# Two homes for raw expert weights, early table reads, and activations turned inside the next gate product

**Profile.** How to read it: one execution, slowest core, us unless ns; L and a number is a source line. 1 busy time by engine, 2 the same in 40 slices (tenths; PEclk the granted TensorE clock), 3 DMA queues, 4 the chain that set the end, 5 groups by cost and what they waited for, 6 DMA issues and landing times.

```text
span 910.3 us, 14854 instructions
## 1 busy us (share of the span) xinstructions
PE 826.7 (91%) x4221; PEld 688.1 (76%) x4222; DVE 464.4 (51%) x952; ACT 400.3 (44%) x663; POOL 180.0 (20%) x248
## 2 busy tenths in 40 slices
PE   5999998999999999999979999977998999998930
PEld 5899997777777777588868888866776787776720
DVE  6612213424333342345556767676768566667606
ACT  7311114555455564312133434343567466566514
POOL 0127802111101000000000000013343344442220
PEclk9999999999999999999999999989999999999975
DMA  8231110211212121454426232217899899999668
GB/s 313 33 102 46 37 56 24 93 69 71 74 64 92 52 87 69 187 210 144 152 96 239 109 116 94 93 70 260 301 273 371 266 256 299 304 266 344 151 126 335
DMA packets 40272, 144.33 MB, mean 159 GB/s; under 512 B 4704, under 2 KB 5088, under 8 KB 40240
## 3 DMA queue, kind: packets, MB, share of 16 engines
q1 hardware_dynamic: 28096, 100.53, 29.8%
q0 software_dynamic: 7664, 26.61, 13.0%
q10 hardware_dynamic: 4480, 16.78, 5.0%
HBM read 108.75 MB, written 35.16 MB: 158 GB/s over the span
## 4 chain that ended last, share of the span: by engine, by line
PE 79%; DVE 6%; DMA 6%; ACT 4%; issue 4%; DVEq 1%; ACTq 1%; SPq 0%; POOLq 0%
PE bank L444 14%; PE bank L445 13%; PE bank L446 13%; PE bank L730 6%; PE bank L732 5%; PE bank L731 5%; PE bank L638 3%; PE bank L640 3%; PE bank L639 3%; DMA ew_raw<-w_gu 3%; PE bank L537 2%; PE bank L657 2%; PE bank L724 1%; ACT ew_hi L985 1%; PE bank L561 1%
## 5 line engine op out<-in xcount | busy, mean ns | idle before, releaser
L444 PE MATMUL bank<-u_hi,w_hi 128*128 128x512 f32 (+2 forms) x496 | 181.5, 366 | 2.4 <-ACT sig L896 2.3
L445 PE MATMUL bank<-u_lo,w_hi 128*128 128x512 f32 (+2 forms) x496 | 178.6, 360 | 0.0
L446 PE MATMUL bank<-u_hi,w_lo 128*128 128x512 f32 (+2 forms) x496 | 177.5, 358 | 0.0
L1402 DVE TENSOR_TENSOR ew_lo<-ew_raw,ew_hi 128x1024 f32 (+1 forms) x96 | 112.4, 1220 | 40.4 <-ACT ew_hi L985 40.1
L985 ACT ACTIVATE ew_hi<-ew_raw 128x1024 f32 (+1 forms) x96 | 95.8, 1054 | 44.1 <-PE bank L732 30.0
L1090 DVE TENSOR_TENSOR w_lo<-raw,w_hi 128x1024 fp32r<-128x1024 f32 x34 | 48.4, 1423 | 118.1 <-ACT w_hi L802 118.1
L444 PEld LDWEIGHTS bank<-u_hi,w_hi 128*128 128x128 f32 x496 | 93.3, 188 | 13.9 <-issue 3.3
L446 PEld LDWEIGHTS bank<-u_hi,w_lo 128*128 128x128 f32 x496 | 93.4, 188 | 11.0
L445 PEld LDWEIGHTS bank<-u_lo,w_hi 128*128 128x128 f32 x496 | 93.4, 188 | 9.9
L730 PE MATMUL bank<-ew_hi,x_hi 128*128 x192 | 79.5, 414 | 13.7 <-issue 9.3
L1561 POOL COPY idx_s<-idx 128x1 int32 (+1 forms) x24 | 23.6, 982 | 297.0 <-DVE idx L1369 287.0
(11 more groups left out here) (242 smaller groups left out, 1554.4 us busy)
## 6 DMA issues: line engine op xcount, KB each, us to landing
ew_raw<-w_gu SPq DMA_DIRECT2D x64, 512.0 KB, 6.6
raw<-w_seq SPq DMA_DIRECT2D x34, 512.0 KB, 3.3
ew_raw<-w_d SPq DMA_DIRECT2D x32, 512.0 KB, 6.9
sig_scratch<-sig ACTq DMA_DIRECT2D x16, 512.0 KB, 2.6
sig<-sig_scratch ACTq DMA_DIRECT2D x8, 1024.0 KB, 4.9
acc_scratch<-h SPq DMA_DIRECT2D x9, 512.0 KB, 2.6
u_scratch<-u SPq DMA_DIRECT2D x9, 512.0 KB, 2.9
x_in<-x SPq DMA_DIRECT2D x8, 512.0 KB, 6.8
```

The costliest lines, as they stand in the source:

```text
L444: mm(dst, wh, hi[:, cols], start=first, stop=False)
L445: mm(dst, wh, lo[:, cols], start=False, stop=False)
L446: return mm(dst, wl, hi[:, cols], start=False, stop=last_)
L1402: v.tensor_tensor(w[1], ew_raw[:, c, :], w[0].bitcast(F32), ALU.subtract).then_inc(ew_lo_ready, 1)
```

**Timings so far.**

| | us |
|---|---|
| median of 3 executions | 913.93 |
| lowest to highest | 908.09 to 913.94 |
| profiled execution: time, span in the profile | 912.13, 910.3 |
| PE busy, granted clock | 826.7 (91%), 0.969 |
| DVE busy | 464.4 (51%) |
| ACT busy | 400.3 (44%) |
| POOL busy | 180.0 (20%) |

**Computes.**

```python
def _hier_moe(u, w_rg, b_rg, w_re, b_re, w_gate, w_up, w_down):
    t = u.reshape(-1, d)
    g_prob = jax.nn.softmax((t @ w_rg).astype(jnp.float32) + b_rg.astype(jnp.float32), axis=-1)
    g_top, g_idx = lax.top_k(g_prob, 1)
    ...
    e_top, e_idx = lax.top_k(e_sel, TOP_K_INNER)
    e_w = jax.nn.softmax(e_top, axis=-1) * g_top
    expert_id = g_idx * EXPERTS_PER_GROUP + e_idx
    gates = jnp.sum(jax.nn.one_hot(expert_id, N_EXPERTS, dtype=jnp.float32) * e_w[..., None], axis=1)
    hg = jnp.einsum('nd,edf->nef', t, w_gate)
    hu = jnp.einsum('nd,edf->nef', t, w_up)
    h = jax.nn.silu(hg) * hu * gates[:, :, None].astype(t.dtype)
    y = jnp.einsum('nef,efd->nd', h, w_down)
    return y.reshape(b, lp, d)
...
    h = h + mixed @ w_o
    h = h + _hier_moe(_rms_norm(h, ffn_norm_g), w_rg, b_rg, w_re, b_re, w_gate, w_up, w_down)
...
    y = _rms_norm(h, final_norm_g)
```

**Change tried.**

- Raw expert weights have two homes: even experts in the old place (moved up by 2 KB), odd ones at the start of the memory. Block c of an expert is loaded when the low part of block c of the expert two before it is made. The load of expert 1 is issued in the last step of the router's stage, before the last tile's normalized rows are stored.
- The first three high parts of expert 0 are made in the last step of the router's stage. VectorE begins on low parts once GpSimd has passed the waits of its second gather.
- TensorE reads the table for both products of a step at its start. Activations of tile j-1 are turned after the second of eight steps of gate_up of tile j; the second token tile is turned inside the first product. ScalarE copies the down product out ahead of the rounded activations.
- Final norm: ScalarE takes the mean and the root in one instruction, its function table is loaded ahead, and all eight output tiles have their own buffer.
- The router's weights are loaded later, to another place.

```diff
-        w_r = at("w_r", [P, KT, NR], F32, M0 + 32768)
+        w_r = at("w_r", [P, KT, NR], F32, C0 + 13152)
+        assert 13152 + KT * NR * 4 <= 13888
...
-        ew_raw = at("ew_raw", [P, NEC, 1024], F32, M0 + 8192)
+        EVEN = (M0 + 10240) // 4096
+        assert EVEN * 4096 == M0 + 10240 and M0 + 10240 + NEC * 4096 <= C0
+        ew_raw = at("ew_raw", [P, EVEN + NEC, 1024], F32, 0)
-        ew_hi = at("ew_hi", [P, 2 * NEC, 1024], F32R, 57344)
-        ew_lo = at("ew_lo", [P, 2 * NEC, 1024], F32R, 57344 + 49152)
+        HI_AT, LO_AT = 57344 // 4096, (57344 + 49152) // 4096
+        def ew_block(n):
+            return ew_raw[:, ds(n, 1), :].rearrange("p o n -> p (o n)")
...
             load_blocks(2, NPROJ + NGATE + 2)
             sp.wait_ge(att_lo, NCH)
             sp.dma_start(wo_raw[:], A["w_o"].rearrange("k p n -> p k n")).then_inc(wo_in, 16)
-            sp.dma_start(w_r[:], A["w_router"]).then_inc(rest_in, 16)
             sp.dma_start(gffn[:], A["g_ffn"].partition_broadcast(P)).then_inc(rest_in, 16)
             load_blocks(NPROJ + NGATE + 2, NBLK)
+            sp.wait_ge(mixed, KT)
+            sp.dma_start(w_r[:], A["w_router"]).then_inc(rest_in, 16)
             def store_rows(i):
...
                     sp.dma_start(acc_d.ap()[SEQ:SEQ + P, :], h[:, 0, :]).then_inc(h_stored[0], 16)
+                if i == TT - 1:
+                    sp.wait_ge(wo_done, TT)
+                    load_expert(1, 0)
                 sp.wait_ge(u2_ready, i + 1)
...
                     sp.dma_start(u2_d.ap()[SEQ:SEQ + P, :], u2[:, 0, :]).then_inc(u2_stored[0], 16)
-            def load_expert(e, before):
+            def load_expert(e, base, freed=None):
                 for c in range(NEC):
-                    if before is not None:
-                        sp.wait_ge(ew_lo_ready, before * NEC + (c + 1))
+                    if freed is not None:
+                        sp.wait_ge(ew_lo_ready, freed + (c + 1))
+                        sp.wait_ge(ew_in[c], e * 16)
                     src, k = (A["w_gu"], c) if c < GUC else (A["w_d"], c - GUC)
-                    sp.dma_start(ew_raw[:, c, :], src[ds(e, 1)].rearrange("o p (k n) -> p (o k) n", n=1024)[:, k, :]).then_inc(ew_in[c], 16)
+                    sp.dma_start(ew_block(base + c),
+                                 src[ds(e, 1)].rearrange("o p (k n) -> p (o k) n", n=1024)[:, k, :]).then_inc(ew_in[c], 16)
...
                 if i == 1:
                     sp.wait_ge(wo_lo_ready, KT)
-                    load_expert(0, None)
+                    load_expert(0, EVEN)
                 if i >= 1:
                     store_rows(i - 1)
             store_rows(TT - 1)
-            with sp.Fori(1, NE) as e:
-                load_expert(e, e - 1)
+            with sp.Fori(1, NE // 2) as r:
+                load_expert(r * 2, EVEN, r * (2 * NEC) - 2 * NEC)
+                load_expert(r * 2 + 1, 0, r * (2 * NEC) - NEC)
             sp.wait_ge(plan_ready, 1)
...
                 sp.dma_start(h_all[:, i, :], acc_d.ap()[i * P:(i + 1) * P, :]).then_inc(acc_in[i], 16)
             for i in range(TT):
                 sp.wait_ge(out_ready, i + 1)
-                sp.dma_start(out[i], o_sb[:, i % 4, :]).then_inc(out_stored[i % 4], 16)
-            for s in range(4):
-                sp.wait_ge(out_stored[s], 16 * TT // 4)
+                sp.dma_start(out[i], o_sb[:, i, :]).then_inc(out_stored, 16)
+            sp.wait_ge(out_stored, 16 * TT)
...
             def three(dst, hi, lo, slot, cols, first, last_):
-                wh, wl = (w[:, ds(slot * NEC + cols[0], 1), cols[1]].rearrange("p o n -> p (o n)") for w in (ew_hi, ew_lo))
+                wh, wl = (ew_block(slot * NEC + (first_block + cols[0]))[:, cols[1]].bitcast(F32R) for first_block in (HI_AT, LO_AT))
                 mm(dst, hi, wh, start=first, stop=False)
                 mm(dst, hi, wl, start=False, stop=False)
                 return mm(dst, lo, wh, start=False, stop=last_)
-            def gate_up(j, s):
-                before = table(pe, T_EXP, j, NE - 1)
+            def gate_up(j, s, before, at_, between):
                 slot = before % 2
                 pe.wait_ge(x_hi_ready, j + 1)
                 pe.wait_ge(x_lo_ready, j + 1)
...
                         pe.wait_ge(ew_lo_ready, before * NEC + (k // 2 + 1))
                     last = three(bk(2 + s), x_hi[:, s, k, :], x_lo[:, s, k, :], slot,
                                  (k // 2, slice(k % 2 * 2 * DE, (k % 2 + 1) * 2 * DE)), k == 0, k == KT - 1)
+                    if k == at_:
+                        between()
                 last.then_inc(gu_done, 1)
             def turn_h(j, s):
...
                     last = nc.tensor.transpose(bk(4)[:, k * P:(k + 1) * P], he[:, s, k * P:(k + 1) * P], ident)
                 last.then_inc(he_turned, 1)
-            def down(j, s):
-                before = table(pe, T_EXP, j, NE - 1)
+            def down(j, s, before):
                 slot = before % 2
                 pe.wait_ge(h_hi_ready, j + 1)
                 pe.wait_ge(h_lo_ready, j + 1)
...
                 for s in range(2):
                     j = r * 2 + s
-                    gate_up(j, s)
-                    down(j - 1, 1 - s)
+                    e_before, e_now = table(pe, T_EXP, j - 1, NE - 1), table(pe, T_EXP, j, NE - 1)
+                    gate_up(j, s, e_now, 1, lambda: turn_h(j - 1, 1 - s))
+                    down(j - 1, 1 - s, e_before)
                     if not last:
                         turn_x(j + 2, s, r + 1)
-                    turn_h(j, s)
+            e_zero, e_one_ = table(pe, T_EXP, 0, NE - 1), table(pe, T_EXP, 1, NE - 1)
             turn_x(0, 0, 0)
-            gate_up(0, 0)
-            turn_x(1, 1, 0)
-            turn_h(0, 0)
-            gate_up(1, 1)
+            gate_up(0, 0, e_zero, 5, lambda: turn_x(1, 1, 0))
+            gate_up(1, 1, e_one_, 1, lambda: turn_h(0, 0))
             turn_x(2, 0, 1)
-            down(0, 0)
+            down(0, 0, e_zero)
             turn_x(3, 1, 1)
-            turn_h(1, 1)
             with pe.Fori(1, more) as r:
                 expert_pair(r)
             expert_pair(more, last=True)
-            down(more * 2 + 1, 1)
+            e_last = table(pe, T_EXP, more * 2 + 1, NE - 1)
+            turn_h(more * 2 + 1, 1)
+            down(more * 2 + 1, 1, e_last)
...
                     blend(KT - 1, 1, None)
+            def keep_ew_hi(before, j, part):
+                for c in range(*part):
+                    act.wait_ge(ew_in[c], before * 16 + 32)
+                    if c == part[0]:
+                        after(act, gu_done if c == 0 else down_done, j)
+                    out_ = ew_block((before + 1) % 2 * NEC + (HI_AT + c)).bitcast(F32R)
+                    fn(out_, ew_block(before % 2 * EVEN + c), ACT.Copy).then_inc(ew_hi_ready, 1)
             for i in range(TT):
                 act.wait_ge(h_ready, i + 1)
                 act.wait_ge(sumsq, 8 + i)
...
                 fn(h_t[:, i % 2, 0:4, :].rearrange("p k n -> p (k n)"), bk(4), ACT.Copy).then_inc(ht0_ready, 1)
                 act.wait_ge(ms_ready, 4 + i)
                 fn(st[:, 2, i:i + 1], st[:, 1, i:i + 1], ACT.Sqrt).then_inc(rt_ready, 1)
+                if i == TT - 1:
+                    act.wait_ge(wo_done, TT)
+                    keep_ew_hi(-1, 0, (0, 3))
                 act.wait_ge(gate_in, i + 1)
...
                     fn(st[:, 6, 0:1], par[:, 0:1], ACT.Sqrt)
-            def keep_ew_hi(before, j, part):
-                for c in range(*part):
-                    act.wait_ge(ew_in[c], before * 16 + 32)
-                    if c == part[0]:
-                        after(act, gu_done if c == 0 else down_done, j)
-                    out_ = ew_hi[:, ds((before + 1) % 2 * NEC + c, 1), :].rearrange("p o n -> p (o n)")
-                    fn(out_, ew_raw[:, c, :], ACT.Copy).then_inc(ew_hi_ready, 1)
             def keep_xt_hi(j, s):
                 act.wait_ge(x_turned, j + 1)
...
                         split_next(j, SECOND_BLOCKS)
                     if not last:
                         keep_xt_hi(j + 2, s)
+                    keep_y(j - 1, 1 - s, r - 1 + s)
                     keep_ht_hi(j, s)
-                    keep_y(j - 1, 1 - s, r - 1 + s)
-            act.wait_ge(wo_done, TT)
-            keep_ew_hi(-1, 0, (0, 4))
+            keep_ew_hi(-1, 0, (3, 4))
             act.wait_ge(u2_stored[0], 16 * (TT // 2 + 1))
...
             more = act.value_load(texp_i[0:1, T_PAIRS:T_PAIRS + 1], min_val=5, max_val=13) + 2
+            keep_xt_hi(1, 1)
             split_next(0, FIRST_BLOCKS)
             gate_sig(0, 0)
-            keep_xt_hi(1, 1)
+            split_next(0, SECOND_BLOCKS)
             keep_ht_hi(0, 0)
-            split_next(0, SECOND_BLOCKS)
             split_next(1, FIRST_BLOCKS)
...
             keep_xt_hi(3, 1)
+            keep_y(0, 0, 0)
             keep_ht_hi(1, 1)
-            keep_y(0, 0, 0)
             with act.Fori(1, more) as r:
...
```

(33 more changed lines are left out.)

**Estimate beforehand.** TensorE was taken to bound the kernel, with only its idle time and the stage's two ends to win. Gains of 7 + 5 + 1 + 2 = 15 us, cut to 13, gave 913.9 - 13 = 901 us, range 892 to 910.

**After the run.** Slower: a run takes 0.77% more time than it did.

The changed kernel takes 918.33 us in the median of 11 executions (915.73 to 922.82), the kernel before 911.23 us in the median of 11 (908.09 to 915.66). The ratio is 1.0077 with a 95% interval of 1.0054 to 1.0100: the change makes the kernel 0.8% slower, by some 7 us. The profiled execution of the changed kernel took 922.82 us, the slowest of its 11, and that of the kernel before 912.13 us.

The account below looks back on a forecast made before the run.

Parts of the forecast that it names:

- early table reads and the transposes behind the next product's first steps hide about 5 of these 14.9 us: Expert stage: of TensorE's waits, 10.2 us in "issue" and 4.7 us for gated activations, about 5 us would be hidden.
- the 10.2 us of "issue": TensorE's waits under that label at the first product, in 14 places, in the kernel before.
- The loads: 7 of 8.8 us as gone: Two tile-by-tile expert stretches: loads running further ahead would remove 7 of TensorE's 5.84 + 2.94 = 8.8 us idle.
- the 5.84 us of the first stretch: TensorE's idle time where experts follow each other tile by tile: busy 21.16 of 27 us.
- 2.94 us of the second: TensorE's idle time in another stretch where experts follow tile by tile: busy 16.06 of 19 us.
- the way to the other side: Strongest case against a gain: early load delays the first gather, single-tile experts stay DMA-bound, reads stack before products: 916 us.
- The second token tile turned inside the first product: 1 us: Expert stage: the wait before the second product goes; 1 us gain left, as the first product may start later.
- the second wait for rounded tokens, 1.6 us: TensorE's wait before the second product, part of 4.4 us for rounded tokens; the other 2.8 us precede the first product.
- The final norm: 2 us: End of kernel: ScalarE's 1.28 us table load moves ahead of the data, plus a little for free output buffers: 2 us.

**Why the prediction was wrong.**

I forecast 901 us, 13 us faster, at 0.68 odds, with a range of 892 to 910 us. The kernel became 7 us slower (918.3 against 911.2 us), outside the range.

**The main cause.** The gated activations of a tile are turned two steps into the next gate product instead of ahead of it, 1.6 us later. With this moved alone in the kernel before, with nothing else of the change, it took 919.9 us against 911.7 us (ratio 1.0081, interval 1.0042 to 1.0121). With all of the change but the order of the expert stage, the kernel took 910.3 us against 911.6 us. The turn starts a relay: ScalarE rounds the turned activations and then makes high parts of the next expert, VectorE makes low parts, gates the activations of the tile, makes more low parts, and only then the low part of the turned activations, for which the down product waits. TensorE's pauses ahead of the down product grew from 1.0 to 17.8 us, against 15.6 us of pauses around the turn that went. With the turn moved alone they grew to 17.8 us too, against 12.4 us that went; how much of its 8 us is pauses, and how much TensorE's clock behind them, was not separated.

**The step that failed: "early table reads and the transposes behind the next product's first steps hide about 5 of these 14.9 us".** I counted TensorE's waits as its own overhead, which more work in front of them would fill. They were slack in a relay that was as long as TensorE's work. In the kernel before, VectorE's low part of the turned activations and the down product behind it, in a tile that meets a new expert:

```profile
751.80 0.41 DVE L1412 TENSOR_TENSOR h_lo<-bank,h_hi 128x256 fp32r<-128x256 f32 x1
```

```profile
752.60 0.50 PE L730 MATMUL bank<-ew_hi,h_hi 128*128 x1 [0.20 <-issue]
```

The low part ended at 752.21 us, 0.39 us ahead. In 8 of the 24 tiles this distance was 0.39 to 0.42 us, which is what lies between the two where TensorE is seen to wait (0.37 to 0.40 us in the changed kernel's pauses). So in these tiles nothing was to spare, and a later start of the relay came through in full. The profile's label misled me too: part of the 10.2 us of "issue" were reads behind a wait, and in the changed kernel pauses labelled "issue" were waits for VectorE's last piece. TensorE's pauses ahead of the turn and right behind it, 15.6 us in sum, did all go in the changed kernel; none of it stayed won.

**The loads: 7 of 8.8 us as gone.** The mechanism was there: between the third and the eighth down product, ScalarE waited 4.7 us for loads of expert weights in the kernel before, not at all with two homes and the old order, and 2.6 us, once, in the changed kernel. Its size was put too high, for two reasons. The idle time was counted twice: the 5.84 us of the first stretch (680 to 707 us) are to the last hundredth the six pauses around the turn that lie in it, and 2.8 of the 2.94 us of the second (810 to 829 us) are such pauses too, and they are all among the 14.9 us of the other step. And TensorE's pauses from the third to the eighth down product and from the eighteenth to the end shrank by only 2.2 and 1.1 us with two homes and the old order, and in the changed kernel the first shrank by 0.4 us and the second grew by 1.1 us.

**What the homes cost** had no term of its own in the sum. I named it as the way to the other side: the earlier load collides with the last store of normalized rows, and the first gather comes 3 us late. This did happen, at about half the size. The store took 5.0 us to land in place of 2.6 us. GpSimd's first gather waited for it and was issued 2.6 us ahead of the end of the router's last work on VectorE, in place of 4.2 us, and the first gate product came 7.0 us behind that end in place of 5.5 us (5.5 to 6.7 us in three kernels with one home, 7.0 to 7.4 us in five with two). VectorE waited 0.9 us for GpSimd there too, and the two were not separated. With two homes and the old order it was 7.4 us, and TensorE's pauses grew by 2.7 us in one stretch of the stage, the cause of which was not isolated. Homes, early load and new final norm together gained 1.3 us (ratio 0.9974, interval 0.9947 to 1.0000). That the 916 us I gave for this way lie near the result is luck in the main, as they left the turn out.

**The second token tile turned inside the first product: 1 us.** Not seen as a gain. I took the second wait for rounded tokens, 1.6 us, as gone; 1.4 us of it stand inside the first product now. From the first gate product to the third down product the changed kernel took 39.8 us, before 38.3 us.

**The final norm: 2 us.** The table load moved ahead and free output buffers were right in mechanism, 1.2 us in size.

Put together, the profiled executions have 1.5 us lost ahead of the stage, 6.6 us in it, and 1.2 us gained behind it: 6.9 us, where the medians differ by 7.1 us.

What the change did right shows on GpSimd. In the kernel before, the copy of the index for the second gather took 3.00 us, beside three low parts on VectorE (613.12 to 616.61 us):

```profile
613.64 3.00 POOL L1561 COPY idx_s<-idx 128x1 int32 x1 [3.40 <-issue]
```

In the changed kernel VectorE waits until it is through:

```profile
616.75 0.18 POOL L1576 COPY idx_s<-idx 128x1 int32 x1 [1.92 <-issue]
```

The Trainium skill, page "SBUF — State Buffer", section "SBUF: two separate sides", says that a VectorE operation with two inputs in SBUF and a GpSimd operation that reads SBUF share a pair of ports as an exclusive lock, and that the second one blocks fully. The trace agrees: 3.00 us beside the subtractions, ending with them, and 0.18 us without them. It was worth little here, as this gather is not the one that the first product waits for, and VectorE paid 0.9 us of waiting for it.

**What to carry to other kernels.**

Where an engine at 97% busy is fed by a relay over two others, look at how far ahead of each of its products the last input ends before moving a piece of its work later, and take off the time that lies between the two where it surely waits: filling a pause on the busy engine delays whoever waits for that piece, and the pause comes back further down, here 15.6 us out and 16.8 us in. A pause labelled "issue" that ends a constant 0.37 to 0.40 us after another engine's write is a wait for it. Count idle time of a stretch and waits by their releaser once, as they are the same time. Put register reads where no wait stands ahead of them, and undo such a move together with what was built around it: in the changed kernel, the turn put back alone, with the early reads left, cost 12.7 us more than the kernel before.

**What the runs showed of the hardware.**

Register reads right behind a wait are not hidden. Behind turned activations that had been waited for, one read of the table left 0.70 or 0.73 us of pause on TensorE and two left 1.39 us; with the branch of the loop in the same place it was 1.27 to 1.32 us and 2.07 to 2.10 us. Where reads follow a long operation that waits for nothing new, as ScalarE's behind its 1.0 us copy of the down product in the kernel before, the next operation starts at once or within 0.44 us.

A store can land later behind a load: the last store of normalized rows, 512 KB, landed 2.6 us after its issue, and 5.0 us after it where the 3 MB of an expert's weights had been issued 5 to 9 us ahead of it.

Pauses below 2 us can be followed by TensorE's lower clock level. A down product takes 3.0 us as a rule. The one at 790.67 us in the changed kernel, behind a pause of 1.80 us, took 4.6 us (busy time of TensorE, its weight loads, VectorE, ScalarE and GpSimd, then granted clock, DMA share and GB/s):

```profile
784.00:790.00 6.00, 4.87 (x23) 3.67 (x21) 4.66 (x5) 4.19 (x6) 2.89 (x4) 1.00 1.03 361
790.00:796.00 6.00, 5.33 (x21) 4.29 (x21) 1.20 (x3) 0.00 (x0) 0.83 (x2) 0.72 1.06 360
```

The granted clock is 1.00 (2.4 GHz) in the first stretch and 0.72 in the second, part of it at 1.2 GHz. Another down product, at 706.87 us behind a pause of 2.09 us, took its 3.0 us. So a pause can cost about 1.6 us more than its length, and not each one does.
